# A two-layer trunk with mixers, a dense and a routed feed-forward: three of four output projections as plain fp32 products, x loaded first, last rows summed by VectorE

**Profiler page.** How to read it: one execution, slowest core, us unless ns; L and a number is a source line. 1 busy time by engine, 2 the same in 40 slices (tenths; PEclk the granted TensorE clock), 3 DMA queues, 4 the chain that set the end, 5 groups by cost and what they waited for, 6 DMA issues and landing times.

```text
span 1424.9 us, 20387 instructions
## 1 busy us (share of the span) xinstructions
PE 1358.3 (95%) x7063; PEld 1153.6 (81%) x7063; DVE 1188.5 (83%) x1175; ACT 955.1 (67%) x971; POOL 218.4 (15%) x148
## 2 busy tenths in 40 slices
PE   6979999999987999999999999999999999999995
PEld 6967999989865888888888888888888888888873
DVE  5996544467987899989999889988999898998997
ACT  5443434434533888888888888888888888888871
POOL 1000000000006512012011201201201111110173
PEclk9999999999997999999999999999999999999998
DMA  9814656645515999999999999999999999999980
GB/s 306 295 60 148 207 178 189 194 148 185 166 64 205 359 396 368 397 389 372 385 377 375 384 376 391 369 401 380 369 388 378 370 391 375 391 368 378 385 344 30
DMA packets 154090, 435.76 MB, mean 306 GB/s; under 512 B 8219, under 2 KB 49839, under 8 KB 154042
## 3 DMA queue, kind: packets, MB, share of 16 engines
q1 hardware_dynamic: 150010, 421.69, 80.0%
q0 software_dynamic: 2736, 9.09, 1.7%
q10 hardware_dynamic: 1296, 4.33, 1.0%
HBM read 426.65 MB, written 8.43 MB: 305 GB/s over the span
## 4 chain that ended last, share of the span: by engine, by line
PE 84%; DVE 11%; ACT 2%; SPq 1%; issue 1%; DMA 0%; POOL 0%; DVEq 0%; POOLq 0%; ACTq 0%
PE pair L1366 27%; PE pair L1368 27%; PE pair L1367 27%; DVE w_lo L898 3%; DVE work L964 2%; PE pair L1648 2%; DVE stats L934 1%; ACT w_hi L674 1%; DVE w_lo L910 1%; DVE row_max L1019 1%; DVE xs L940 0%; ACT work L721 0%; PE pair L1600 0%; DVE xs L946 0%; DMA raw<-in_w_in_dram 0%
## 5 line engine op out<-in xcount | busy, mean ns | idle before, releaser
L910 DVE TENSOR_TENSOR w_lo<-raw,w_hi 128x1024 fp32r<-128x1024 f32 x627 | 795.3, 1312 | 46.5 <-ACT w_hi L689 25.8
L689 ACT ACTIVATE w_hi<-raw 128x1024 fp32r<-128x1024 f32 x672 | 709.1, 1061 | 166.5 <-PE pair L1368 162.8
L1366 PE MATMUL pair<-w_hi,a_hi 128*128 128x512 f32 (+1 forms) x992 | 389.2, 392 | 5.7 <-DVE a_lo L926 3.3
L1368 PE MATMUL pair<-w_hi,a_lo 128*128 128x512 f32 (+1 forms) x992 | 385.3, 388 | 0.0
L1367 PE MATMUL pair<-w_lo,a_hi 128*128 128x512 f32 (+1 forms) x992 | 384.5, 388 | 0.0
L573 POOL TENSOR_TENSOR w_lo<-raw,w_hi 128x1024 fp32r<-128x1024 f32 x45 | 112.1, 2491 | 739.3 <-ACT w_hi L689 739.3
L1366 PEld LDWEIGHTS pair<-w_hi,a_hi 128*128 128x128 f32 x992 | 188.0, 190 | 43.5 <-DVE a_lo L926 4.2
L1368 PEld LDWEIGHTS pair<-w_hi,a_lo 128*128 128x128 f32 x992 | 187.3, 189 | 38.3
L1367 PEld LDWEIGHTS pair<-w_lo,a_hi 128*128 128x128 f32 x992 | 187.9, 189 | 36.9
L898 DVE TENSOR_TENSOR w_lo<-raw,w_hi 128x2048 fp32r<-128x2048 f32 x59 | 134.8, 2289 | 96.5 <-ACT w_hi L674 96.4
L1366 PE MATMUL pair<-w_hi,h_hi 128*128 128x512 f32 x536 | 210.2, 392 | 5.0 <-DVE h_lo L1293 5.0
(11 more groups left out here) (218 smaller groups left out, 850.1 us busy)
## 6 DMA issues: line engine op xcount, KB each, us to landing
raw<-in_moe_wg_dram SPq DMA_DIRECT2D x112, 1024.0 KB, 7.5
raw<-in_moe_wu_dram SPq DMA_DIRECT2D x112, 1024.0 KB, 7.2
raw<-in_moe_wd_dram SPq DMA_DIRECT2D x112, 1024.0 KB, 7.7
raw<-in_w_in_dram SPq DMA_DIRECT2D x18, 1024.0 KB, 5.9
raw<-in_ffn_wg_dram SPq DMA_DIRECT2D x11, 1024.0 KB, 5.3
raw<-in_ffn_wu_dram SPq DMA_DIRECT2D x11, 1024.0 KB, 5.4
raw<-in_ffn_wd_dram SPq DMA_DIRECT2D x11, 1024.0 KB, 5.1
raw<-in_w_o_dram SPq DMA_DIRECT2D x8, 1024.0 KB, 8.8
```

Of the source, the lines that this page charges most:

```text
L689: nc.scalar.activation(w_hi[:, n % SPLIT_SLOTS, half], raw[:, n % RAW_SLOTS, half], ACT.Copy).then_inc(w_hi_ready, 1)
L910: nc.vector.tensor_tensor(w_lo[:, slot, half], raw[:, n % RAW_SLOTS, half], w_hi[:, slot, half].bitcast(F32), ALU.subtract).then_inc(w_lo_ ...
L1366: nc.tensor.matmul(target, s_hi, m_hi, start=first, stop=False)
L1368: return nc.tensor.matmul(target, s_lo, m_hi, start=False, stop=last)
```

**Starting point.**

- median of 3 runs: 1429.57 us (1427.14 to 1429.83)
- profiled execution: 1426.75 us, span 1424.9 us
- TensorE matmul busy: 1358.3 us, 95%
- VectorE busy: 1188.5 us, 83%
- ScalarE busy: 955.1 us, 67%
- GpSimd busy: 218.4 us, 15%
- DMA: 435.76 MB, mean 306 GB/s

**Computes.**

```python
D_MODEL, SEQ, DEPTH, D_FF, N_EXPERTS, TOP_K, D_FF_EXPERT = 1024, 256, 2, 2816, 8, 2, 3584

def hybrid_mixer(x, ...):                 # four mixers of 256 columns each
    z = x @ w_in                          # 1024 -> 9 x 256
    y_pool  = pool_mixer(p_in, pool_w) * pool_scale
    y_sconv = short_conv_mixer(sb, scg, sh, sconv_w)
    y_attn  = diff_attention(q, k, v, ...)      # then RMS norm with subln_g
    y_conf  = conformer_conv(ca, cg, ...)       # 31 taps, layer norm, silu
    return concatenate([y_pool, y_sconv, y_attn, y_conf]) @ w_o

for l in range(DEPTH):
    x = layer_norm(DN_ALPHA * x + hybrid_mixer(x, ...))
    if l == 0: f = (silu(x @ wg) * (x @ wu)) @ wd
    else:      f = sum over the top 2 of 8 experts of gate * swiglu_e(x)
    x = layer_norm(DN_ALPHA * x + f)
```

**Patch.**

- Output projection: only the short convolution's unit is still split. The other three multiply the unsplit activations (y32) by the raw weights in plain fp32; their raw slots are free once TensorE has used them, and they take no split slot. The residual is added to the banks after the first product, not ahead of it.
- The pool and attention outputs are evicted with their scales by ScalarE instead of VectorE; the window sums of the pool mixer move behind the input projection, and ScalarE's evictions and splits change order.
- Start: x is loaded ahead of the first unit, the first unit in four parts with splits of its own, the first constants on ScalarE's queue, and GpSimd's pool weights wait for the first projection.
- End: GpSimd does no low parts in the last item and only gathers; VectorE multiplies and adds the gathered rows in the middle of the last item. The last down projection, the last combination and the last LayerNorm go by column halves, both token tiles together.

```diff
-BY_POOL_LAST = {("u", 1, 2), ("d", 0, 2), ("u", 2, 2)}
+BY_POOL_LAST = set()
...
+PLAIN = [wo + n for wo in WO_UNIT for n in (1, 2, 3)]
+SPLIT = [n for n in range(MOE_UNIT) if n not in PLAIN]
...
+        def raw_free(engine, n):
+
+            if n in PLAIN:
+                engine.wait_ge(w_used, n + 1)
+            else:
+                wait_lo(engine, n)
...
@@ SyncE
-            first = CONST_AT["first"][1]
-            sp.dma_start(cst[:, 0:first], consts[:, 0:first]).then_inc(first_loaded, 16)
+            for t in range(TT):
+                sp.dma_start(xs[:, t, :], x[0, t * P:(t + 1) * P, :]).then_inc(x_loaded[t], 16)
             for n, (src, k) in enumerate(FIRST_UNITS):
-                if n == 1:
-                    for t in range(TT):
-                        sp.dma_start(xs[:, t, :], x[0, t * P:(t + 1) * P, :]).then_inc(x_loaded[t], 16)
+                if n == 0:
+                    own = k // FIRST_PARTS
+                    for p in range(FIRST_PARTS):
+                        sp.dma_start(tiles(first_part(raw, p), own), src[:, own * p:own * p + own, :]).then_inc(first_unit[p], 16)
+                    continue
...
@@ GpSimd
+            pool.wait_ge(z_ready, 1)
             for l in range(DEPTH):
...
-                pool.wait_ge(rows_gathered, 16 * 2 * TT)
+                pool.wait_ge(picks_ready, 2)
+                pool.wait_ge(y_stored, last * 16 + 32)
                 for t in range(TT):
                     for j in range(2):
-                        step(nc.gpsimd.tensor_scalar(y_rows[:, t, j, :], y_rows[:, t, j, :], row_gate[:, t, j:j + 1], None, ALU.mult))
-                        total = nc.gpsimd.tensor_tensor(acc[:, t, :], acc[:, t, :], y_rows[:, t, j, :], ALU.add)
...
+                        gather_rows(row_idx[:, t, j:j + 1], y_store.rearrange("i p n -> (i p) n"), y_rows[:, t, j, :],
+                                    last + (MAX_ITEMS * P), rows_gathered)
@@ ScalarE
+            first = CONST_AT["first"][1]
+            act.dma_start(cst[:, 0:first], consts[:, 0:first]).then_inc(first_loaded, 16)
...
                 if l == 0:
-                    hi_of_unit(1)
-                    hi_of_x(0)
+                    hi_of_x(0, (0, 1))
+                    hi_of_first(0)
+                    hi_of_x(0, (2, 3))
+                    for p in range(1, FIRST_PARTS):
+                        hi_of_first(p)
+                    units[0] = 1
                     hi_of_unit(2)
...
+                hi_of_y(l, 0)
                 aT_out(l, 1)
-                hi_of_y(l, 0)
-                hi_of_y(l, 1)
+                act.wait_ge(pool_psum, l + 1)
+                for h in range(2):
+                    ins = nc.scalar.activation(y32[:, h, :], bank[3][:, 256 * h:256 * h + 256], ACT.Copy,
+                                               scale=cols[:, l, R_PS + h:R_PS + h + 1])
+                ins.then_inc(pool_y, 1)
                 hi_of_unit(1)
-                hi_of_y(l, 2)
+                if l == 0:
+                    hi_of_unit(1)
+                else:
+                    for part in range(PARTS):
+                        hi_part(LEAD, part, MOE_UNIT, 0)
+                act.wait_ge(oT_psum, l + 1)
+                nc.scalar.activation(y32[:, 4:6, :], tiles(bank[0][:], 2), ACT.Copy, scale=cols[:, l, R_SG:R_SG + 1]).then_inc(o_y, 1)
...
-            act.wait_ge(w_used, used_through(last, PARTS * len(LAST) - 1))
             act.wait_ge(y_stored, last * 16 + 32)
-            nc.scalar.activation(y_sb[:, 0:512], bank[4][:], ACT.Copy).then_inc(y_half, 1)
+            for h in range(2):
+                act.wait_ge(y_psum, h + 1)
+                nc.scalar.activation(y_sb[:, 512 * h:512 * h + 512], bank[4 + h][:], ACT.Copy).then_inc(y_half, 1)
@@ VectorE
-                    if i == 8:
-                        window_sums(l)
                     conv_taps(l, Z_TAPS[i])
                 lo_of_y(l, 0)
-                conv_taps(l, 2)
+                window_sums(l)
...
-                dve.wait_ge(pool_psum, l + 1)
-                for h in range(2):
-                    ins = nc.vector.tensor_scalar(y32[:, h, :], bank[3][:, 256 * h:256 * h + 256],
-                                                  cols[:, l, R_PS + h:R_PS + h + 1], None, ALU.mult)
-                ins.then_inc(pool_y, 1)
-                conv_taps(l, 2)
-                lo_of_y(l, 1)
+                conv_taps(l, 4)
...
-                dve.wait_ge(oT_psum, l + 1)
-                nc.vector.tensor_scalar(y32[:, 4:6, :], tiles(bank[0][:], 2), cols[:, l, R_SG:R_SG + 1], None, ALU.mult).then_inc(o_y, 1)
-
...
+                if part == end_of(LAST, "d", 1):
+                    dve.wait_ge(rows_gathered, 16 * 2 * TT)
+                    for j in range(2):
+                        for t in range(TT):
+                            ins = nc.vector.scalar_tensor_tensor(acc[:, t, :], y_rows[:, t, j, :], row_gate[:, t, j:j + 1], acc[:, t, :],
+                                                                 ALU.mult, ALU.add)
+                        step(ins)
...
-            layer_norm(3, sums_ready, lambda t, h: acc[:, t, 512 * h:512 * h + 512])
+            dve.wait_ge(ln_loaded, 32 * 4)
+            for h in range(2):
+                for t in range(TT):
+                    dve.wait_ge(comb_psum, TT * h + t + 1)
+                    half = acc[:, t, 512 * h:512 * h + 512]
+                    ins = nc.vector.tensor_tensor(half, half, bank[2 * t + h][:], ALU.add)
+                step(ins)
...
@@ TensorE
-            def mix_out(l, n):
-
-                pe.wait_ge(y_lo, NWO * l + n + 1)
-                down(2 * WO_ORDER[n], a_hi, a_lo, wo_psum if n == NWO - 1 else None)
+            def mix_plain(l, n, t):
+
+                pair, u = WO_ORDER[n], WO_UNIT[l] + n
+                if t == 0:
+                    assert units[0] == u
+                    units[0] += 1
+                    pe.wait_ge((pool_y, sconv_y, o_y, conf_y)[pair], l + 1)
+                    pe.wait_ge(raw_loaded[u % RAW_SLOTS], 16 * loads_through(u))
+                rows_ = tiles(raw[:, u % RAW_SLOTS, :], 2)
+                for k in range(2):
+                    for h in range(2):
+                        last = nc.tensor.matmul(bank[4 + 2 * t + h][:], y32[:, 2 * pair + k, t * P:(t + 1) * P],
+                                                rows_[:, k, 512 * h:512 * h + 512], start=False, stop=(n == NWO - 1 and k == 1))
...
-                residual(2 * l)
                 attend(l, 0)
                 attend(l, 1)
+
+                pe.wait_ge(y_lo, l + 1)
+                down(2 * WO_ORDER[0], a_hi, a_lo, True)
...
-                mix_out(l, 0)
+                residual(2 * l, first=False)
...
-                mix_out(l, 1)
+                for t in range(TT):
+                    mix_plain(l, 1, t)
...
+                mix_plain(l, 2, 0)
                 pe.wait_ge(conf_sq, l + 1)
                 for h in range(2):
                     last = nc.tensor.matmul(bank[1][:, 256:512], c("mean"), xsq[:, h, :], start=(h == 0), stop=(h == 1))
                 last.then_inc(conf_var, 1)
-                mix_out(l, 2)
-                mix_out(l, 3)
+                mix_plain(l, 2, 1)
+                for t in range(TT):
+                    mix_plain(l, 3, t)
...
-            down_parts(LAST, 3, last, slice(0, 4))
-
-            pe.wait_ge(y_half, 2)
-            for q in range(4):
-                t, h = q // 2, q % 2
-                nc.tensor.matmul(bank[q][:], gatedT[:, t * P:(t + 1) * P], y_sb[:, 512 * h:512 * h + 512],
-                                 start=True, stop=True).then_inc(comb_psum, 1)
+            for h in range(2):
+                half = slice(512 * h, 512 * h + 512)
+                for part in range(PARTS * len(OWN), PARTS * len(LAST)):
+                    i, unit, s = parts_of(LAST)[part]
+                    if h == 0:
+                        wait_lo_part(pe, LAST, part, LEAD_PARTS, last)
+                    m_hi, m_lo = split_pair(MOE_UNIT + len(LEAD) + i, 2)
+                    row = 2 * unit[2] + s
+                    ins_ = product(y_pair[:, half], (h_tiles[0][:, row, :], h_tiles[1][:, row, :]), (m_hi[:, s, half], m_lo[:, s, half]),
+                                   False, part == PARTS * len(LAST) - 1)
+                ins_.then_inc(y_psum, 1)
+            for h in range(2):
+                pe.wait_ge(y_half, h + 1)
+                for t in range(TT):
+                    nc.tensor.matmul(bank[2 * t + h][:], gatedT[:, t * P:(t + 1) * P], y_sb[:, 512 * h:512 * h + 512],
+                                     start=True, stop=True).then_inc(comb_psum, 1)
```

More of the change, by code:

```diff
@@ L348, in hybrid_trunk @@
         raw_loaded = [sem(f"raw_loaded{s}") for s in range(RAW_SLOTS)]
+        first_unit = [sem(f"first_unit{p}") for p in range(FIRST_PARTS)]
+        first_hi, first_lo = sem("first_hi"), sem("first_lo")
         w_hi_ready, w_lo_ready, w_used = sem("w_hi_ready"), sem("w_lo_ready"), sem("w_used")
@@ L681, in hi_part @@
```

(97 more changed lines are left out.)

89 lines of the change are left out of this document (41 added, 48 removed).

**Outcome.** Change in run time: -1.6%.

The kernel went from 1428.76 us (4 runs, 1427.14 to 1429.83) to 1405.95 us (4 runs, 1404.61 to 1406.37): 22.8 us less, ratio 0.9843 with a 95% interval of 0.9828 to 0.9858. The profiled executions, on which the rest is built, lie 20.8 us apart (spans 1424.9 and 1404.1 us). The prediction was 1412 us, 1404 to 1422.

What follows compares the result with a forecast made beforehand. It took VectorE as the mixers' limit from 80 to 105 us, then TensorE, which is never idle mid-run, so earlier savings carry through. Start 3.5, mixers 6 and end 8 sum to 17.5 us off 1429.6 us: 1412 us, range 1404 to 1422.

Steps and rivals of the forecast that it cites:

- the mixers: Once a layer, VectorE the limit from 80 to 105 us: dropping splits and evictions leaves about 3 us a layer, 6 us.
- the start: Before the first product: x first and the first weight split in quarters bring it near 13 us; about 3.5 us kept.
- the end: Last item and tail: sums moved off GpSimd give 5 us, column halves 3 us more, together 8 us.
- about 3 us a layer: Mixers: what is left once TensorE, with 4.1 us longer work per layer, becomes the limit; 6 us for both layers.
- its four figures of VectorE's load: Mixers, given for 80 to 105 us: VectorE busy 4.88, 4.86, 4.96, 5.00 of 5 us, so the limit.
- is full in any case: Start: TensorE is full from 20 to 60 us, so about 3.5 us of the earlier first product are kept.
- forecast as 5 and 3: End: 5 us from removing GpSimd beside VectorE's last splits, 3 us from the tail by column halves with shared LayerNorm.
- The price that the forecast named for this term: End: moving the sums to VectorE costs it about 5 us some 25 us earlier, and three splits more.
- The rival of the forecast: Mixers and last expert: half-clock plain products, VectorE overloaded by 5 us, start gain only 3 us; near 1447 us; slower 0.03.
- Its price of 8 us a layer: Slower case, mixers: TensorE at half clock through the plain products pays 8 us per layer more.

**Why the prediction was right in direction and range, and where its sum was off.**

The main cause of the measured 22.8 us (1428.76 to 1405.95 us) is that three output projections a layer are no longer split into rounded high and low parts for three fp32r products: they run as plain fp32 products on the raw weights. With the splits alone put back the kernel took 1420.78 us, 14.8 us more than the changed kernel. By the landmarks of the traces the mixers gave 12.2 us; the 14.8 us also hold what the new order of the work costs when the splits are in it. The second cause is that GpSimd no longer works beside VectorE in the last item: with its weight splits and its multiplications and additions of the gathered rows alone put back the kernel took 1411.84 us, 5.9 us more.

- Direction and range: the forecast was 1412 us (1404 to 1422), the result 1405.95 us, near the lower end of the range. Its three terms were 3.5 us for the start, 6 us for the mixers, 8 us for the end; the traces give 1.1, 12.2 and 7.7 us (together 20.8 us between the profiled runs, with 0.2 us lost in the items). Two of three terms were mis-sized, in opposite directions, so it is partly luck that the sum came within some 6 us: 2.4 us too much at the start hide as many of the 6.2 us too little in the mixers.

- Mixers, forecast 6 us, measured 7.0 and 5.2 us in the two layers (from the last eviction of the input projection to the LayerNorm): the term that was most mis-sized. The mechanism was right: VectorE was the limit, lost its splits, and TensorE became the limit with longer products. The price was right as well: a plain fp32 product of 512 columns took 0.86 us (6.87 us for eight) against 0.69 us for the three split ones. The Trainium skill, FP8 and Floating Point Precision, section TensorE Precision Notes, gives true FP32 four passes through the array; the trace agrees nearly, 0.86 us being 3.7 times the 0.23 us of one fp32r pass. What failed is the step from there to "about 3 us a layer", for which the forecast shows no sum: its own numbers, 10.5 us off VectorE and 4.1 us more on TensorE, leave 6.4 us, and the 5.8 us that it puts ahead of the end of the convolution taps leave 1.7 us. It charged the extra 4.1 us but left out what TensorE lost before, 8.0 us of waits on VectorE between 76 us and the first LayerNorm (7.4 us in layer 1), and the half clock that followed them (granted 0.50 from 85 to 90 us, 0.75 from 105 to 110 us; 0.58 and 0.73 from 390 to 400 us). After the change the waits are 1.2 us a layer and the clock is 1.00 from 74 us to the first LayerNorm and from 374 us to the third. By an estimate for layer 0, 6.8 us of waits went, and some 4 us of work at the lower clock (about twelve products at 0.43 instead of 0.23 us, and the small products of pool and convolution), less the 4.1 us: about 7 us. TensorE works longer, but without holes and at full speed. With the splits put back TensorE was busy 2.01 of 5 us from 100 us, then had 0.59 of the clock and took 0.43 us for a product of 0.23 us. One reading of the forecast was off as well: its four figures of VectorE's load are those of 80 to 100 us; from 100 to 105 us it was 4.40 of 5 us.

- The prediction priced the evictions by ScalarE as part of VectorE's relief (1.6 us a layer). Moved back to VectorE alone, they put off the third LayerNorm by 1.7 us and left the kernel at 1405.42 us: worth next to nothing once TensorE is the limit.

- Start, forecast 3.5 us kept: wrong. The first product did come early, by 5.6 us (the forecast had estimated 3.7), but that TensorE "is full in any case" from 20 to 60 us, on which the forecast rested, is no proof that an earlier start is kept. VectorE was the limit behind it (14.93 of 15 us from 45 to 60 us in both kernels), and its chain moved by only 1.1 us. After the change TensorE is busy 11.38 of those 15 us, 15.00 before: the head start turned into a wait. What moved the chain, by the traces, is the fourth weight unit, which ScalarE splits ahead of the sine for the rotary angles and of the fifth unit: it came at 24.81 us before and at 23.74 us after, 1.07 us earlier, and VectorE's low part of the fifth unit at 32.41 and 31.34 us, 1.07 us earlier too. With the old start put back alone these were 25.29 and 32.90 us, the first LayerNorm began 1.6 us later, and the kernel took 1406.58 us, within the noise of 1405.95 us. To take that unit's wait away, the small loads ahead of it on SyncE's queue were issued two units later: ScalarE then split it 3.7 us earlier, but the sine came only 0.4 us earlier, since VectorE's block of rotary angles stands right behind (it ends at 26.37 us after the change and at 25.42 us before, because a third weight split now stands ahead of it). The kernel took 1405.93 us, with 2.8 us of a new wait of TensorE for one of the moved loads in it. So the fourth unit's landing and the angles hold the stage together, 0.4 us apart; moving both was not tried.

- End, forecast 8 us, measured 7.7 us: 5.2 us until the last split product and 2.5 us behind it, forecast as 5 and 3. VectorE's splits of 128x1024 beside GpSimd's work took up to 3.4 us, without it 1.22 us, all thirty of them. The Trainium skill, SBUF — State Buffer, section Who interferes with whom, has the shared port pair of VectorE and GpSimd as the only contention between engines, and an exclusive lock; the trace agrees as far as VectorE's two-input subtract goes (1.22 us alone, up to 3.4 us beside GpSimd), and that nothing else contends no run here shows. With that work of GpSimd alone put back, the stretch from the last transposes to the last split product took 15.4 us instead of 11.2 us (16.4 us before), so the neighbour is 4.2 of the 5.2 us. The 2.5 us of the tail stayed in that kernel; that the column halves gave them is argued from the trace and was not tried alone. The price that the forecast named for this term, VectorE's four multiply-adds (4.99 us from 1354.08 us) and the three splits, was small: TensorE has one wait in the whole end of the item, of 1.0 us.

- The rival of the forecast, half clock through the plain products and VectorE overloaded in the last item, did not come: the clock was 1.00 from 76 to 118 us, with TensorE busy 5.00 of every 5 us from 80 to 100 us, where before it had waited 4.5 us for VectorE and then had 0.50 of the clock. Its price of 8 us a layer was too small for its own condition: by an estimate from the 0.86 us of a plain product, twenty-four of them at half clock take some 20 us more than at full clock.

**What to carry to other kernels.**

Where the engine that prepares operands is the limit, a dearer product that needs no preparation can win: here 4.1 us more of TensorE a layer took 9 us off VectorE, and TensorE no longer fell to half clock. Count the waits on the limiting engine, and the work at the lower clock behind them, as part of what comes back, not only the work that is removed. An early first product was worth only what the next limiting engine's chain moved, so follow that chain to the end of the stage. And keep GpSimd's elementwise work away from VectorE's last steps, where a slow one ends in the path.

**What the runs showed that was not expected.**

The beginning of the routed items takes up to 3 us more or less with the same work, and so hides differences of one to two us. From the first gather to the first transposes of the items took 45.2 us in the changed kernel (429.3 to 474.5 us), 43.6 us with the old start and 42.3 us with the evictions on VectorE (431.0 to 473.3 us); the granted clock from 440 to 445 us was 0.57, 0.73 and 1.00. The window of the last one, beside those shown above:

```profile
440.00:445.00 5.00, 5.00 (x22) 4.14 (x23) 2.25 (x2) 2.76 (x3) 5.00 (x8) 1.00 0.09 36
```

Of these three the kernel that arrived first had the lowest clock, but that is no rule: the kernel before, which arrived at 442.6 us, took 44.2 us with 0.73 in the same place, and the one with the splits put back, which arrived at 446.5 us, took 42.3 us with 1.00. Each is one execution, so what sets the clock there stays open. A small gain ahead of such a stage cannot be read from the total time; it has to be read at the landmark ahead of it.
